# Depthwise convolution of the second layer: two frames per block of weights, eight taps of sixteen channels on the partitions, and column sums taken half a step later

**Profiler page.** One profiled execution on the slowest core, in us unless ns is written; L12 is line 12 of the kernel. 1 busy time (PEld: TensorE's weight loads), 2 busy tenths in 40 slices (PEclk: granted clock), 3 DMA queues, 4 the chain that ended last, 5 costly groups with the idle time before them and its releaser, 6 DMA issues.

```text
span 1743.7 us, 39578 instructions; the slowest of 8 cores (1723.6 to 1743.7 us)
## 1 busy us (share of the span) xinstructions
PE 1524.9 (87%) x13452; PEld 895.1 (51%) x13452; DVE 899.5 (52%) x1802; ACT 902.3 (52%) x1852; POOL 581.7 (33%) x811
## 2 busy tenths in 40 slices
PE   3467899999999888999999767799999999999985
PEld 2234566666677545666777554344444444444432
DVE  1146566564554666665655441236364553636456
ACT  1134555656777445567777542445354353535452
POOL 2146555545444455554554460100101110010012
PEclk9789999999999999999999878999999999999997
DMA  8934421424221112211211143755544555454433
GB/s 150 173 58 72 80 78 42 110 56 110 56 73 40 57 54 74 74 50 62 74 38 62 46 99 74 163 139 143 157 126 144 158 152 155 133 168 117 136 99 145
DMA packets 129500, 174.21 MB, mean 100 GB/s; under 512 B 35092, under 2 KB 94664, under 8 KB 129304
## 3 DMA queue, kind: packets, MB, share of 16 engines
q1 hardware_dynamic: 106568, 132.36, 26.0%
q0 software_dynamic: 22736, 39.33, 12.0%
HBM read 133.71 MB, written 60.01 MB: 111 GB/s over the span
## 4 chain that ended last, share of the span: by engine, by line
PE 52%; DVE 13%; DMA 11%; issue 8%; ACT 5%; POOL 4%; SPq 4%; DVEq 1%; ACTq 0%; POOLq 0%
PE pS L842 5%; PE pO L804 5%; DMA vo<-T 5%; PE pA L830 5%; PE pB L704 5%; PE pB L830 5%; PE pA L704 5%; PE pS L830 4%; PE pM L865 3%; PE pT L865 3%; PE pS L783 3%; SPq L1484 2%; PE pA L721 2%; DMA u_scr<-u 2%; PE pB L816 2%
## 5 line engine op out<-in xcount | busy, mean ns | idle before, releaser
L939 ACT ACTIVATE PT<-pS 128x512 bf16<-128x512 f32 (+2 forms) x390 | 213.9, 573 | 86.2 <-PE pS L783 85.2
L704 PE MATMUL pA<-w,xnT 128*128 128x512 bf16 x640 | 159.3, 394 | 14.1 <-DMA w<-w_in 12.7
L804 PE MATMUL pO<-VA,PT 128*128 128x130 bf16 x2176 | 146.1, 221 | 17.7 <-DVE T L1143 15.3
L704 PE MATMUL pB<-w,xnT 128*128 128x512 bf16 x640 | 154.2, 385 | 8.1 <-ACT T L921 7.5
L842 PE MATMUL pS<-U,cw 128*32 128x512 bf16 (+3 forms) x2560 | 129.4, 345 | 26.7 <-DMA U<-u_scr 14.0
L804 PEld LDWEIGHTS pO<-VA,PT 128*128 128x128 bf16 x2176 | 134.0, 99 | 25.2 <-issue 22.3
L783 PE MATMUL pS<-qT,KT 128*128 128x256 bf16 x726 | 132.5, 275 | 10.6 <-ACT PT L939 10.6
L939 ACT ACTIVATE PT<-pM 128x512 bf16<-128x512 f32 (+1 forms) x194 | 111.4, 574 | 56.2 <-PE pM L783 56.0
L1184 DVE SCALAR_TENSOR_TENSOR u<-tb,pB 128x512 bf16<-128x512 f32 (+2 forms) x72 | 45.3, 629 | 130.7 <-PE pB L830 106.0
L830 PE MATMUL pA<-XN,w1a 128*128 128x512 bf16 (+2 forms) x432 | 96.6, 369 | 8.4 <-ACT tb L965 5.4
L704 PEld LDWEIGHTS pA<-w,xnT 128*128 128x128 bf16 x640 | 62.1, 100 | 77.6 <-issue 23.6
(11 more groups left out here) (195 smaller groups left out, 3210.1 us busy)
## 6 DMA issues: line engine op xcount, KB each, us to landing
U<-u_scr SPq DMA_DIRECT2D x224, 135.0 KB, 3.0
x_scr<-xg SPq DMA_DIRECT2D x33, 512.0 KB, 2.6
x1n<-x_scr SPq DMA_DIRECT2D x33, 512.0 KB, 4.7
xg<-x SPq DMA_DIRECT2D x32, 512.0 KB, 3.9
xt<-x_scr POOLq DMA_DIRECT2D x32, 512.0 KB, 5.8
y<-xt SPq DMA_DIRECT2D x32, 512.0 KB, 2.8
ko<-T SPq DMA_DIRECT2D x32, 256.0 KB, 4.2
vo<-T SPq DMA_DIRECT2D x32, 256.0 KB, 4.5
```

The lines of the kernel that those rows point to most:

```text
L704: mm = pe.matmul(bank[b][:, :], input_of(piece[1])[:, dt, :], w0[:, j, dt, :], start=dt == 0, stop=dt == 7)
L804: mm = pe.matmul(bank[b][0:w, c * 130 : (c + 1) * 130], PT[:, p, k, o : o + w], values[:, key_slot(n, j), x, :], start=q == 0 and k == 0 a ...
L939: act.activation(out=PT[:, p % NPT, k, 0:e], in_=bank[b][:, 0:e], func=AF.Exp, scale=0.125).then_inc(out[b], 1)
```

**Starting point.**

| what | value |
|---|---|
| time, median of 3 runs | 1743.12 us (1739.43 to 1747.54) |
| the profiled execution's own time | 1745.53 us |
| its span on the slowest core (the cores: 1723.6 to 1743.7 us) | 1743.7 us |
| TensorE busy | 1524.9 us, 87% |
| VectorE busy | 899.5 us, 52% |
| ScalarE busy | 902.3 us, 52% |
| GpSimd busy | 581.7 us, 33% |
| granted TensorE clock, mean of this core | 0.960 |
| chain that ended last | PE 52%, DVE 13%, DMA 11%, issue 8% |

**Reference program.**

```python
def _conv_layer(x, conv_state, norm_g, w_in, w_dw, b_dw, ln_g, ln_b, w_out):
    xn = _rmsnorm(x, norm_g)
    z = jnp.einsum('btd,de->bte', xn, w_in)
    a, b, g = jnp.split(z, [C_WIDTH, 2 * C_WIDTH], axis=-1)      # C_WIDTH = 1024
    u = a * jax.nn.sigmoid(b)
    if conv_state is None:
        ctx = jnp.pad(u, ((0, 0), (CONV_WIDTH - 1, 0), (0, 0)))  # CONV_WIDTH = 31
    else:
        ctx = jnp.concatenate([conv_state.astype(u.dtype), u], axis=1)
    c = lax.conv_general_dilated(ctx, w_dw.astype(ctx.dtype)[:, None, :], window_strides=(1,),
                                 padding='VALID', dimension_numbers=('NWC', 'WIO', 'NWC'),
                                 feature_group_count=C_WIDTH) + b_dw.astype(ctx.dtype)
    c = jax.nn.silu(_layernorm(c, ln_g, ln_b)) * jax.nn.silu(g)
    y = x + jnp.einsum('btc,cd->btd', c, w_out)
    return y, ctx[:, -(CONV_WIDTH - 1):]
```

**Patch.** Each block of 32 weight columns now serves 16 channels and two neighbouring frames, and the 128 partitions of the input hold 16 channels at eight shifts, so that one product has 256 columns for 512 frames; a step has two halves of 4 times 4 products, 32 as before. For this the frames of a segment are held apart as even and odd ones: the rows of x1 are loaded and y stored with a stride of two. A buffer u with 16 columns of halo for either kind is written to DRAM for each step (the halo is kept by VectorE with two small copies), and is read back as runs over eight rows into U8. The convolution's output (yc, by ScalarE) has frames and channels mixed over the partitions; four DMAs sort it into yb, and GpSimd then makes the square that ScalarE made before. ST stands behind PA of the step five later, where it stood at the end of the step four later. The order at the end of the last group is changed, and all the normalisation pieces of the step in which P2S stands come behind its PG. Weights and channel rows are permuted on the host.

```diff
-PITCH = SEQ + 32
+ROW = 16 + 256
+WINDOW = 128 * ROW
...
+def token_rows(g, i):
+
+    first = offset_of(g, i)
+    n = tiles_of(g)[i]
+    c0, w = next((c0, w) for _, _, c0, w in segments(g) if c0 <= first < c0 + w)
+    base = 0 if n == SAMPLE else 128 * prompt_tile(n) - (first - c0)
+    out, p = [], 0
+    while p < width_of(n):
+        b, m = divmod(first - c0 + p, w // 2)
+        size = min(width_of(n) - p, w // 2 - m)
+        out.append((p, size, base + 2 * m + b))
+        p += size
+    return out
...
-        half = len(norms) if c == 0 else (len(norms) + 1) // 2
+        half = len(norms) if c == 0 else 0 if c == 4 else (len(norms) + 1) // 2
         out.extend([("PB", g, c), ("PA", g, c)])
+        if s >= 5:
+            out.append(("ST", *steps[s - 5]))
+            if steps[s - 5][1] == 7:
+                out.append(("P2S", steps[s - 5][0], 0))
         out.extend(closing.get(s, []))
...
         if s >= 3:
             out.append(("CV", *steps[s - 3]))
-        if s >= 4:
-            out.append(("ST", *steps[s - 4]))
-            if steps[s - 4][1] == 7:
-                out.append(("P2S", steps[s - 4][0], 0))
         while tails:
...
-    out.extend([("P2C", p, 7), ("P2B", p, 6), ("CV", e, 5), ("ST", e, 4), ("P2B", p, 7), ("CV", e, 6), ("ST", e, 5), ("XT", p, 1), ("XT", p, 2), ("CV", e, 7), ("ST", e, 6)])
+    out.extend([("P2C", p, 7), ("P2B", p, 6), ("ST", e, 3), ("CV", e, 5), ("ST", e, 4), ("P2B", p, 7), ("XT", p, 1), ("XT", p, 2)])
     tails = [("TL", p, (i, j)) for i in range(len(tiles_of(p))) for j in range(2)]
     tail(tails)
-    out.extend([("ST", e, 7), ("P2S", e, 0), ("XT", p, 3)])
+    out.extend([("CV", e, 6), ("CV", e, 7), ("ST", e, 5)])
+    tail(tails)
+    out.extend([("ST", e, 6), ("XT", p, 3)])
+    tail(tails)
+    out.extend([("ST", e, 7), ("P2S", e, 0)])
     tail(tails)
     out.append(("P2R", e, 0))
...
-    u_d = nc.dram_tensor("u_scr", [3, D, PITCH], BF16)
+    u_d = nc.dram_tensor("u_scr", [8 * NG, 2, WINDOW], BF16)
...
-    cw = sb1("cw", [128, 8, 4, 8, 32], BF16)
+    cw = sb1("cw", [128, 8, 8, 4, 32], BF16)
...
-    u = sb1("u", [128, 3, 512], BF16)
-    U4 = sb1("U4", [128, 3, 4, 540], BF16)
+    u = sb1("u", [128, 3, 2, ROW], BF16)
+    halo = sb1("halo", [128, 8, 2, 16], BF16)
+    U8 = sb1("U8", [128, 3, 8 * ROW], BF16)
+    yc = sb1("yc", [128, 2, 512], BF16)
     tb = sb1("tb", [128, 2, 512], F32)
     SG = sb1("SG", [128, 2, 8, 512], BF16)
     yb = sb1("yb", [128, 2, 8, 512], BF16)
-    ysq = sb1("ysq", [128, 2, 512], BF16)
+    ysq = sb1("ysq", [128, 3, 512], BF16)
...
+    def u_rows(s, b, first, size):
+
+        return bass.AP(u_d, (2 * s + b) * WINDOW + first, [[row_of(s // 8), 128], [2 * WINDOW, 8], [1, size]])
...
-                at.wait_ge(u4_in[s % 3], 64 * segments_upto(s))
+                at.wait_ge(u8_in[s % 3], 32 * slot_uses(s))
                 at.wait_ge(*free(*piece))
                 first = 0
                 for _, _, c0, w in segments(n):
-                    for r in range(8):
-                        for q in range(4):
-                            mm = pe.matmul(bank[b][32 * q : 32 * q + 32, c0 : c0 + w], cw[:, x, q, r, :], U4[:, s % 3, q, first + 4 * r : first + 4 * r + w], start=r == 0, stop=r == 7, tile_position=(0, 32 * q))
-                    first += w + 28
+                    v = w // 2
+                    for half in range(2):
+                        for r in range(4):
+                            for q in range(4):
+                                o = (4 * half + q) * row_of(n) + first + 4 * r
+                                mm = pe.matmul(bank[b][32 * q : 32 * q + 32, c0 + half * v : c0 + half * v + v], cw[:, x, 4 * half + q, r, :], U8[:, s % 3, o : o + v], start=r == 0, stop=r == 3, tile_position=(0, 32 * q))
+                    first += v + 16
                 mm.then_inc(full[b], 1)
             elif kind == "ST":
                 Tn = tokens_of(n)
-                at.wait_ge(ones_ready, 1)
-                at.wait_ge(*copied("CV", n, x))
+                at.wait_ge(constants_set, 9)
+                at.wait_ge(ysq_ready, step_of(n, x) + 1)
                 at.wait_ge(*free("ST", n, "m"))
                 mm = pe.matmul(bank["pO0"][:, 0:Tn], onesb[:, :], yb[:, n % 2, x, 0:Tn], start=x == 0, stop=x == 7)
                 if x == 7:
                     mm.then_inc(full["pO0"], 1)
                 at.wait_ge(*free("ST", n, "s"))
-                mm = pe.matmul(bank["pO1"][:, 0:Tn], onesb[:, :], ysq[:, x % 2, 0:Tn], start=x == 0, stop=x == 7)
+                mm = pe.matmul(bank["pO1"][:, 0:Tn], onesb[:, :], ysq[:, step_of(n, x) % 3, 0:Tn], start=x == 0, stop=x == 7)
...
-                if n >= 2:
-                    at.wait_ge(*complete("TL", n - 2, (len(tiles_of(n - 2)) - 1, 1)))
+                t = step_of(n, x)
+                if t >= 2:
+                    at.wait_ge(y_in[t % 2], 64 * segments_upto(t - 2, 2))
 
                 at.wait_ge(o_sq, 4 * NT)
-                act.activation(out=yb[:, n % 2, x, 0:Tn], in_=bank["pS1"][:, 0:Tn], func=AF.Identity, bias=cols[:, 2, x : x + 1])
-                act.activation(out=ysq[:, x % 2, 0:Tn], in_=bank["pS1"][:, 0:Tn], func=AF.Square, bias=cols[:, 2, x : x + 1]).then_inc(out["pS1"], 1)
+                for _, _, c0, w in segments(n):
+                    for half in range(2):
+                        r = slice(c0 + half * w // 2, c0 + (half + 1) * w // 2)
+                        op = act.activation(out=yc[:, t % 2, r], in_=bank["pS1"][:, r], func=AF.Identity, bias=cols[:, 2 + 3 * half, x : x + 1])
+                op.then_inc(out["pS1"], 1)
...
                 if s >= 3:
-                    at.wait_ge(u_kept[s % 3], 16 * segments_upto(s - 3))
-                dve.scalar_tensor_tensor(u[:, s % 3, 0:Tn], tb[:, x % 2, 0:Tn], 1.0, bank["pB"][:, 0:Tn], ALU.add, ALU.mult).then_inc(out["pB"], 1)
+                    at.wait_ge(u_kept[s % 3], 16 * stores_upto(s - 3))
+                if not begins_sequence(n):
+
+                    at.wait_ge(halo_taken, s - 7)
+                    dve.tensor_copy(u[:, s % 3, :, 0:16], halo[:, x, :, :]).then_inc(halo_put, 1)
+                at.wait_ge(constants_set, 8)
+                first = 0
+                for _, _, c0, w in segments(n):
+                    v = w // 2
+                    op = dve.scalar_tensor_tensor(u[:, s % 3, :, first + 16 : first + 16 + v], tb[:, x % 2, c0 : c0 + w].rearrange("p (b m) -> p b m", b=2), 1.0, bank["pB"][:, c0 : c0 + w].rearrange("p (b m) -> p b m", b=2), ALU.add, ALU.mult)
+                    first += v + 16
+                op.then_inc(out["pB"], 1)
+            elif kind == "PG":
+
+                s = step_of(n, x)
+                e = row_of(n)
+                at.wait_ge(*copied("PA", n, x))
+                if not begins_sequence(n):
+                    at.wait_ge(halo_put, puts_upto(s))
+                dve.tensor_copy(halo[:, x, :, :], u[:, s % 3, :, e - 16 : e]).then_inc(halo_taken, 1)
...
-                taps = wsh[:, x * 32 : (x + 1) * 32].rearrange("p (q r) -> p q r", q=4)
+                taps = wsh[:, x * 64 : (x + 1) * 64].rearrange("p (a b) -> p a b", b=2)
                 for q in range(4):
-                    op = pool.tensor_tensor(cw[:, x, q, :, :], blk[:, :].unsqueeze(1).to_broadcast([128, 8, 32]), taps[:, q, :].unsqueeze(2).to_broadcast([128, 8, 32]), ALU.mult)
+                    a = taps[:, 8 * q : 8 * q + 8, :].unsqueeze(2).to_broadcast([128, 8, 16, 2])
+                    d = blk.rearrange("p (c b) -> p c b", b=2).unsqueeze(1).to_broadcast([128, 8, 16, 2])
+                    op = pool.tensor_tensor(cw[:, x, 2 * q : 2 * q + 2, :, :].rearrange("p g r (c b) -> p (g r) c b", b=2), d, a, ALU.mult)
                 op.then_inc(cw_ready, 1)
...
+            elif kind == "CLEAR":
+                attention_done(at)
+                pool.memset(u[:, :, :, :], 0.0).then_inc(constants_set, 1)
             elif kind == "ONES":
...
                 if k >= 4:
-                    at.wait_ge(y_kept[k % 4], 16 * (k // 4))
-                pool.dma_start(out=xt[0:w, k % 4, :], in_=x1_d.ap()[tile, 0:w, :]).then_inc(xt_in[k % 4], 16)
+                    at.wait_ge(y_kept[k % 4], 16 * row_loads(k - 4, 4))
+                for p, size, row in token_rows(n, x):
+                    pool.dma_start(out=xt[p : p + size, k % 4, :], in_=x1_rows(tile, row, size)).then_inc(xt_in[k % 4], 16)
+            elif kind == "CV":
+                t = step_of(n, x)
+                Tn = tokens_of(n)
+                at.wait_ge(y_in[t % 2], 64 * segments_upto(t, 2))
+                pool.tensor_tensor(ysq[:, step_of(n, x) % 3, 0:Tn], yb[:, n % 2, x, 0:Tn], yb[:, n % 2, x, 0:Tn], ALU.mult).then_inc(ysq_ready, 1)
...
-                for q, t0, c0, w in segments(n):
-                    sp.dma_start(out=u_d.ap()[q, x * 128 : (x + 1) * 128, 32 + t0 : 32 + t0 + w], in_=u[:, s % 3, c0 : c0 + w]).then_inc(u_kept[s % 3], 16)
+                first = 0
+                for _, _, _, w in segments(n):
```

(92 more changed lines are left out.)

105 lines of the change are left out of this document (53 added, 52 removed).

**Estimate beforehand.** The prediction took TensorE to bound the second pass, where the change acts. It summed 54 us saved, less 12 for the normalising steps and 3 at the end, to 39 us less: about 1703 us, range 1682 to 1730.

**After the run.** Change in run time: +3.4%.

The change made the kernel slower: 1803.14 us (median of 4 runs, 1801.41 to 1808.10) against 1745.15 us before. The ratio is 1.0342, with a 95% interval of 1.0307 to 1.0377, so 58 to 60 us more where 40 us less were forecast.

What follows compares the result with a forecast made beforehand.

Steps and rivals of the forecast that it cites:

- The halved convolution step: Second pass, convolution step of 512 frames on TensorE: falls from 1.84 us to 0.92 to 0.99 us, saving 0.85 to 0.92 us.
- The worth of it: Shorter convolution steps over 56 steps of 512 frames and 8 of 384: 53 to 57 us saved while TensorE bounds.
- 12 us where VectorE is nearly full: Four normalising steps of each group: added halo copies and a later start lose about half of 25 us saved there.
- the sums follow more than a step later, so this hides, except at the end: 3 us: Square on GpSimd, its input by transfer: hidden before the later column sums, except 3 us at the end without covering steps.
- The prediction's rival: Added copies, squares and in-order queues delay sums or gate products about 1 us in each of 72 steps: 1755 us; slower 0.06.

**Why the prediction was wrong.**

**The main cause of the slower kernel is the sorting of the convolution's output by DMA.** Each step sends four small DMAs (eight in the first group) from yc to yb through the sync queue, which works in order and also holds the store of u, the wait for its landing and the reads of it. With these DMAs left out the kernel took 0.9963 of the time before (about 1739 us), with them 1.0342 (about 1805 us): 66 us. With one plain DMA in place of the four or eight it took about 1764 us, so 41 of the 66 us went with the number of DMAs, which take the queue 0.58 us each to issue, and 25 are what one copy, landing and square still cost (by the intervals of the ratios, each of these figures can be off by 5 to 8 us). TensorE's waits for the square show it: 72.3 us with the sorts, 38.8 with one DMA, 0.4 without any.

Where the time went can be read from the start of each group's reciprocal (the groups are nine, and each has one). The table has us, the mean of the eight cores in the profiled execution of each kernel, from the first product of the second pass on:

| kernel | to the 1st reciprocal (first group) | from there to the 8th (seven groups) | to the 9th (last group) | to the end |
|---|---|---|---|---|
| before | 85.7 | 530.6 | 41.8 | 51.0 |
| before, products with half the columns | 84.9 | 504.1 | 39.5 | 51.3 |
| with the change | 113.0 | 550.2 | 52.7 | 49.6 |
| the same, sorts issued by GpSimd | 91.3 | 551.1 | 61.0 | 50.1 |
| the same, one plain DMA for the sorts | 88.3 | 538.5 | 50.0 | 49.1 |
| the same, without sorts | 76.2 | 527.7 | 40.7 | 49.3 |

The sorts cost 37 us in the first of the nine groups, 22 in the next seven and 12 in the last: 71 us in these executions, 66 by the times of all.

**The halved convolution step was forecast rightly in itself.** The step of 512 frames was to fall from 1.84 to between 0.92 and 0.99 us, argued from 64 pairs of weight load and product in 0.78 us; it took 0.99 us.

**The worth of it was set too high.** The prediction took 0.85 us from 62 full steps, 53 to 57 us, less 12 us where VectorE is nearly full. With products of half the columns in the kernel before, and nothing else changed, the time fell by 32 us (interval 21 to 43). The other engines and the loads were close behind: TensorE's waits for ScalarE's tanh rose from 4.8 to 14.8 us and those for the normalised input from 3.0 to 7.9. Here the mechanism was right, the size was 32 and not 41 to 45 us.

**The step that failed is "the sums follow more than a step later, so this hides, except at the end: 3 us".** It judged that the square, now on GpSimd behind a transfer, comes in time for sums that stand half a step later. It took the square (priced by a like product of 1.28 us, measured 1.04) and the transfer as latencies, and compared them with a step of TensorE. It never added up the queue that issues the transfers. That queue had been ahead (it waited 130.7 us for u between 1150 and 1600 us) with four issues of 0.43 us and a landing to wait for in each step. The change replaced these four reads by two of 0.59 us and added four sorts of 0.59: with the landing, the store of u and the input loads and output stores about 7 us a step. In the first group, where two segments double the sorts, a round took 11.6 us, and TensorE had only some 6.2 us of work of its own in a step. There the first sort of a step was issued 6 to 12 us after ScalarE's copy had ended, and the sums of the first eight steps waited 39 of the 72.3 us. That the queue's time was the cause there is shown by the run with the same sorts issued by GpSimd: 22 of the 37 us came back. A latency hides behind a delay of one step; a queue whose round is longer than TensorE's step doesn't, since it sets the pace of every step. In the later groups the round of 7 us is as long as TensorE's own 7.1 us in the steps without output products, but the mean step is 10.2 us; the first sort followed the copy by 1.4 us in the median, and 14 of 64 sums waited. The end, for which the prediction set 3 us, cost more as well: 12 us for the sorts in the last group.

**The order of the normalisation was seen among the changes and not priced.** In the step in which the sums are complete, all normalisation pieces now stand behind the gate product. The reciprocal then stands behind an input scaling that waits 5.04 us for its factor, ScalarE's first silu waits for the reciprocal, and the copy of the convolution's bank stands behind the silu, so TensorE waits 3.6 to 6.9 us in six of the groups and less in others, 37.7 us in all. With this order alone undone the kernel took 20 us less; undone without the sorts, 18 us less than without the sorts alone. The prediction's 12 us for these steps were meant for VectorE's load, not for this.

**The idle stretches cost more than their length.** After a wait of 6.90 us the granted clock was 0.50 (1.2 GHz), and eight products took 3.36 us in place of 1.90. The core's mean clock fell from 0.960 to 0.941. In the second pass TensorE was busy for 608 us with the change and for 590 us without the sorts, with the same products, at a mean granted clock of 0.91 and 0.94 (means of the eight cores): 18 us. The forecast had no term for it, since it expected TensorE to stay full.

**The prediction's rival had the right direction.** It named copies, squares and in-order queues that make sums or gate products wait about 1 us in each step, 1755 us in all; any slower outcome had been given a chance of 6%. TensorE's waits in the second pass rose by 89 us (58 to 147), 1.2 us for each of the 72 steps, though bunched in the first group, and the time went 48 to 50 us further than it said.

In sum: 32 us saved by the products, 66 us lost to the sorts, 18 us to the order, and 8 us not told apart (no more than the scatter of these runs), is 60 us more. A queue on another engine was no way out here: with the sorts issued by GpSimd ahead of its square the kernel took about 1795 us. What it gained in the first group it lost in part in the last, where issues (2.64 us at one step), landing (3.35 us) and square (1.03 us) make one serial round on GpSimd; that this round is the reason there is likely, and not shown. The Trainium skill, "DMA: Bandwidth & Descriptors", section "Issuing engines are not separate DMA queues", says that starting DMAs from several engines saves only the sequencer's time for starting them, which it calls usually small next to the DMA. That little was gained, 10 us, agrees with the first half. The second doesn't hold here, and the measurement decides: four issues took 2.38 us beside a landing of 3.5 us, and eight took 6.09 us.

What stays open: how the 25 us of a single copy divide between landing and square, whether longer runs had a part in the 41 us, and whether the sorts cost the later groups their time by the queue's round or by the longer way to the square.

**What to carry to other kernels.**

Price an added DMA twice: by its latency, and by its issue on the in-order queue that gets it, with every wait for a landing that already stands in that queue; then compare the sum of the round with the step of the bounding engine stage by stage, not with one average. Here a round of 11.6 us beside 6.2 us of work in a step went with a loss of 37 us in one group, a round of 7 us beside a mean step of 10.2 us with one of 22 us in seven. A queue that waits for its producers is ahead and has room, and the size of that wait is a first measure of the room. When pieces are moved in one shared order, follow each engine's list through the step concerned: a copy that frees a bank shouldn't stand behind work that waits for another engine.

**What the runs showed of the hardware.**

- The sorting DMAs, of 1 to 32 KB, took the sync queue 0.58 us each to issue, in the median of 320, and 2.30 us at the longest. The plain one of 128 KB took 0.52 us in the median of 56: the time to issue didn't grow with the bytes.
- 32 products of 256 columns, four side by side with a weight load each, run in 0.99 us at the full clock, 31 ns a pair, while the 64 pairs of the first group with 8 and 64 columns took 0.60 us (1086.07 to 1086.67 us), 9 ns a pair. So the weight loads weren't the bound at 256 columns.
- GpSimd squared 128x512 bf16 elements in 1.04 us (median of 56), where a product of the same width in f32 took 1.28 us.
